# Constants in two transfers, bias tables later, transposes ahead of values, in a two-part transformer kernel on one Trainium2 core

## The edit

The change has four parts. The constants come in two transfers: identity and ones (256 columns) first, as before ahead of the memory, and the other 1104 columns behind weight blocks 0 and 1, ahead of x, with a semaphore of their own. PE waits for it ahead of the key rotation, the first use of any of them. The six bounce transfers, with the wait for the zeros, move from behind x to behind the copies of the rotated key. In the neighbourhood attention PE does the transposes of step s-2 ahead of the values of step s-3.

```diff
@@ tensor @@
         opening(7)
         pe.wait_ge("krg")
+        pe.wait_ge("consts_in")
         pe.matmul(P[7][64:96, :], cst("perm96")[64:96, 64:96], E0.KR[64:96, :], True, True).then_inc("krot")
...
         for s in range(35):
             if s < 32:
                 neighbour_scores(s)
+            if 2 <= s < 34:
+                neighbour_transposes(s - 2)
             if s >= 3:
                 neighbour_values(s - 3)
-            if 2 <= s < 34:
-                neighbour_transposes(s - 2)
@@ sync @@
-        sp.dma_start(CST[:, :], A["cst"]).then_inc(s_first)
+        sp.dma_start(CST[:, 0:256], A["cst"][:, 0:256]).then_inc(s_first)
         sp.dma_start(K0.MIN[0][:, :], A["mem"][0, 0:128, :]).then_inc(s_first)
         sp.dma_start(K0.MIN[1][:, :], A["mem"][0, 128:256, :]).then_inc(s_first, "mem_in")
         sp.dma_start(VEC[:, :], A["vec"]).then_inc(s_vecs, "vec_in")
         stream(1)
+        sp.dma_start(CST[:, 256:CN], A["cst"][:, 256:CN]).then_inc(s_rest, "consts_in")
         for i in range(4):
             sp.dma_start(K0.XIN[i][:, :], A["x"][0, 128 * i:128 * i + 128, :]).then_inc(s_x, "x_in", i)
-        sp.wait_ge("zeros")
-        b = A["bounce"]
-        (six transfers into the bounce buffer)
         before(U.mla_kv)
...
                 ins.then_inc(s_kr, "kr_in")
+        sp.wait_ge("zeros")
+        b = A["bounce"]
+        (the same six transfers)
         sp.wait_ge("qf", 7)
```

More of the change, by code:

```diff
@@ L196, in program @@
     s_first = sem("consts_mem_landed")
+    s_rest = sem("consts_rest_landed")
     s_vecs, s_x = sem("vectors_landed"), sem("x_landed")
@@ L3078, in sync @@
                 ins.then_inc(s_kr, "kr_in")
+        sp.wait_ge("zeros")
+        b = A["bounce"]
+        sp.dma_start(b[0:128].rearrange("(a n) -> a n", a=1), ZB[0:1, :]).then_inc(s_bounce)
+        sp.dma_start(b[128 + RPB:256 + RPB].rearrange("(a n) -> a n", a=1), ZB[0:1, :]).then_inc(s_bounce)
+        for h in range(0, 16, 4):
+            sp.dma_start(b[128 + 29760 * h:128 + 29760 * (h + 4)].rearrange("(h c n) -> h c n", h=4, c=64),
+                         bass.AP(A["na_rpb"].tensor, 465 * h, [[465, 4], [0, 64], [1, 465]])).then_inc(s_bounce, "bounce", h)
         sp.wait_ge("qf", 7)
```

## The program it belongs to

```python
# first_block
mkv = (rms_norm(mem, mem_tok_norm_g) @ w_mem_kv)       # 256 memory tokens -> keys, values
mem_k = rms_norm(mkv[:, :, 0], mem_k_g);  mem_v = mkv[:, :, 1]
for i in range(2):
    h = rms_norm(x, mix_norm_g[i])
    if i == 0:
        u = h @ w_in_e                                 # pool mixer | query | key-value | rotary key
        x = x + concat([pool_mixer(u), mla_mixer(u)]) @ w_out_e
    else:
        q, k, v = split(h @ w_qkv_o)                   # 16 heads of 64
        x = x + neighbourhood_attention(q, k, v, rpb) @ w_out_o
    x = x + memory_cross_attention(rms_norm(x, g), mem_k, mem_v, w_q, q_g, w_o)
    x = x + squared_relu_mlp(rms_norm(x, g), w1, w2)
# second_block: two layers of gated linear attention and MLP on x and a context of 256 tokens
```

## The kernel as it stood

| | before |
|---|---|
| median of 3 runs | 3441.83 us (3441.31 to 3444.06) |
| profiled execution | 3441.64 us, span 3439.8 us |
| PE busy | 3323.8 us, 97% |
| PE weight load busy | 2647.6 us, 77% |
| DVE busy | 1926.4 us, 56% |
| ACT busy | 1259.7 us, 37% |
| POOL busy | 230.3 us, 7% |
| mean DMA rate | 92 GB/s |

### One profiled run, no edit

How to read it: one execution, slowest core, us unless ns; L and a number is a source line. 1 busy time by engine, 2 the same in 40 slices (tenths; PEclk the granted TensorE clock), 3 DMA queues, 4 the chain that set the end, 5 groups by cost and what they waited for, 6 DMA issues and landing times.

```text
span 3439.8 us, 42053 instructions
## 1 busy us (share of the span) xinstructions
PE 3323.8 (97%) x17426; PEld 2647.6 (77%) x17426; DVE 1926.4 (56%) x3403; ACT 1259.7 (37%) x2209; POOL 230.3 (7%) x319
## 2 busy tenths in 40 slices
PE   7989999999999999999999899999999999899999
PEld 6747677887867678877897568888888887568887
DVE  5564578886764578886125675333335336664344
ACT  4453433334463433334112434332233213343333
POOL 1200000001050000000000001000001000000000
PEclk9999999999999999999999999999999999999999
DMA  5302145542212145553311021121111411113321
GB/s 179 103 24 86 38 159 168 174 165 87 85 49 80 43 159 180 175 164 102 118 59 45 19 76 62 58 66 62 62 62 65 134 62 44 56 61 98 98 92 68
DMA packets 210011, 317.00 MB, mean 92 GB/s; under 512 B 5304, under 2 KB 154426, under 8 KB 208540
## 3 DMA queue, kind: packets, MB, share of 16 engines
q1 hardware_dynamic: 194012, 243.00, 22.0%
q0 software_dynamic: 15808, 71.31, 6.1%
HBM read 300.66 MB, written 14.49 MB: 92 GB/s over the span
## 4 chain that ended last, share of the span: by engine, by line
PE 88%; DVE 7%; ACT 4%; DMA 1%; issue 1%; SPq 0%; ACTq 0%; DVEq 0%
PE ps L94 87%; ACT t L100 4%; DVE t L115 3%; DVE t L107 2%; PE ps L97 1%; DVE t L111 0%; DMA t<-in_w_mem_kv 0%; DVE t L121 0%; DVE ps L115 0%; DVE t L124 0%; DMA t<-in_w_in 0%; DVE ps L107 0%; DMA t<-in_mem 0%; DVE t L131 0%; DVE t L118 0%
## 5 line engine op out<-in xcount | busy, mean ns | idle before, releaser
L94 PE MATMUL ps<-t,t 128*128 128x512 f32 (+6 forms) x17008 | 3275.9, 362 | 88.8 <-DVE t L115 41.2
L94 PEld LDWEIGHTS ps<-t,t 128*128 128x128 f32 (+3 forms) x17008 | 2599.3, 186 | 740.6 <-issue 145.7
L100 ACT ACTIVATE t<-t 128x1024 fp32r<-128x1024 f32 (+5 forms) x1164 | 821.6, 738 | 1096.5 <-PE ps L94 852.8
L107 DVE TENSOR_TENSOR t<-t,t 128x1024 fp32r<-128x1024 f32 (+4 forms) x751 | 703.3, 968 | 584.7 <-ACT t L100 580.9
L100 ACT ACTIVATE t<-ps 128x512 f32<-128x512 f32 (+6 forms) x498 | 239.5, 508 | 738.5 <-PE ps L94 704.5
L115 DVE SCALAR_TENSOR_TENSOR t<-t,t,t 128x256 f32<-128x256 f32 (+2 forms) x919 | 433.7, 532 | 17.2 <-ACT t L100 10.8
L107 DVE TENSOR_TENSOR t<-ps,t 128x512 f32<-128x512 f32 (+5 forms) x309 | 190.7, 635 | 210.9 <-PE ps L94 170.7
L115 DVE SCALAR_TENSOR_TENSOR t<-ps,t,t 128x512 f32<-128x512 f32 (+2 forms) x252 | 155.0, 661 | 243.4 <-PE ps L94 223.3
L107 POOL TENSOR_TENSOR t<-t,t 128x64 f32<-128x64 f32 (+2 forms) x213 | 148.0, 719 | 1689.1 <-ACT t L100 1685.5
L100 ACT ACTIVATE t<-t,t 128x256 f32<-128x256 f32 (+4 forms) x272 | 143.4, 551 | 177.6 <-DVE t L107 127.3
L118 DVE COPY t<-ps 128x512 f32<-128x512 f32 (+4 forms) x108 | 49.4, 492 | 212.3 <-PE ps L94 202.4
(11 more groups left out here) (36 smaller groups left out, 256.6 us busy)
## 6 DMA issues: line engine op xcount, KB each, us to landing
t<-in_w_ff SPq DMA_DIRECT2D x64, 1024.0 KB, 5.4
t<-in_w_mlp SPq DMA_DIRECT2D x64, 1024.0 KB, 5.4
t<-in_ada_w POOLq DMA_DIRECT2D x48, 1024.0 KB, 5.9
t<-in_w_in SPq DMA_DIRECT2D x30, 1024.0 KB, 5.3
t<-in_w_qkv_o SPq DMA_DIRECT2D x12, 1024.0 KB, 5.1
t<-in_w_mem_kv SPq DMA_DIRECT2D x8, 1024.0 KB, 7.3
t<-in_w_mem_q SPq DMA_DIRECT2D x8, 1024.0 KB, 5.0
t<-in_w_mem_o SPq DMA_DIRECT2D x8, 1024.0 KB, 5.0
```

What stands on the lines that cost most here:

```text
L94: return Issued(self, self.e and self.e.matmul(o, l, r, start=start, stop=stop, skip_group_check=True))
L100: return Issued(self, self.e and self.e.activation(o, i, f, **kw))
L107: return Issued(self, self.e and self.e.tensor_tensor(o, a, b, op))
```

## Forecast, written ahead of the run

PE was taken as the bound, with 88% of the last-ending chain, so only its idle time or waits in rings could yield. Terms 1.5 + 7.2 + 2.9 + 0 + 4.9 = 16.5 us gave 3425 us, range 3420 to 3432.

## Measured

New time over old: 0.9949, so faster.

The changed kernel takes 3423.87 us as a median of 5 runs (3421.85 to 3429.16), against 3442.03 us of the kernel before on the same chip (5 runs, 3441.31 to 3444.06). The ratio is 0.9949 with a 95% interval of 0.9935 to 0.9964, so the gain is 18.2 us or 0.5%. The forecast was 3425. The profiled execution took 3423.09 us.

A forecast was written before the change was run, and what follows sets the result against it.

The forecast's parts named there:

- (a): Opening: constants in two transfers let the memory land and PE's first transposes start earlier; 1.5 us, bounds 0 to 3.3.
- (b): Opening: bounce copies moved later let weight block 2 land sooner, so PE goes on at 39.1 instead of 46.3; 7.2 us.
- The clock: Block after PE's pause: granted clock 1.00 makes it 7.7 us instead of 10.6; 2.9 us, bounds 0 to 2.9.
- The rival that the clock stays low: Block after the pause: clock stays at 0.71, or ACT and DVE take PE's place; 3428 us, 13 in 100.
- (c): First layer's attention: bounce copies ahead of the w_out_e loads cost 0 us, with cover of some 80 us.
- (d): Neighbourhood attention: transposes ahead of values cut the step from 2.03 to 1.925 us; 4.9 us, bounds -1.5 to 5.7.
- one in each two steps: Neighbourhood attention before: short PE waits on ACT of 0.17, 0.26 and 0.17 us, read as occurring every second step.
- the ring of the values: Neighbourhood attention, new order: DVE, ACT, values and scores take 3.46 us per two steps, under PE's 3.85 us.
- The first rival: Neighbourhood attention: transposes wait for divided probabilities and hold the values, so reordering gives nothing; 3430 us, 14 in 100.
- the third (no earlier memory): Opening: memory lands no earlier, through a transfer's fixed part or the split's cost; 3426.5 us, 10 in 100.
- the one that block 2 is still late: Opening: x's loads fill the queues, so weight block 2 still arrives late; 6.4 us left, 3435 us, 4 in 100.
- The slower one: Bounce drain ahead of w_out_e delays the output projection; slower than before past 123 us, 3445 at 126; 2 in 100.

The follow-up runs named there:

- the filled pause: Kernel before with eight extra 128x512 products on PE, changing no result, in its wait for weight block 2: 3436.69 us in one execution.
- the distance experiment: Changed kernel with the bounce copies behind the wait for the queries, directly ahead of the w_out_e loads: 3425.26 us in one execution.
- the kernel with late values: Old order with values of step s-4 instead of s-3: on the kernel before 3441.12 us, on the changed kernel 3420.50 us median.

## Review

### Why the prediction was right, step by step

**(a) Constants split: 1.5 forecast, 2.0 measured in this pair of executions.** The mechanism was right. The size depends on the executions compared: the first transposes start at 6.16, 6.62, 6.35, 6.39, 6.42 and 6.45 us in the six traces with the split and at 8.16, 8.20, 8.04, 7.92 and 8.15 in the five without, 1.7 us apart on average. I had divided the 565,000 bytes by the steady rate of 389 GB/s; 1.7 us is 332 GB/s, and the queues of the kernel before moved 337 GB/s from 2 to 8.12 us, when its memory had landed. So the bytes at the start move slower than in the stretch that I took the rate from. The rule that I weighed against it, to join small transfers (the Trainium skill, "DMA: Bandwidth & Descriptors", section "Rules for kernel authors"), names transfers under 64 KB. The parts here are 128 and 552 KB, so it did not bear on this edit, and I gave it too much weight. The memory waited for bytes and not for a fixed part. That x stays hidden was right: PE's first projection waits for DVE and not for x. The split alone (0.65 us of 1.8 got through to the third block) shows that this term hung on (b), which the prediction did not say.

**(b) Block 2: 7.2 forecast, 9.27 - 1.99 = 7.28 measured.** The pause after it was 0.25 us, given as 0.3. **The clock: 2.9 forecast, 12.17 - 9.27 = 2.9 measured** (the fourth block against the third), and the filled pause shows the cause. That the size is right to a tenth is luck in part, since that price was 1.4 to 2.9 us between executions. The windows of the changed kernel for the third and fourth block answer to the earlier trace rows:

```profile
37.00:44.70 7.70, 7.47 (x60) 7.13 (x60) 5.98 (x9) 5.13 (x9) 2.61 (x2) 1.00 0.28 99
44.80:52.50 7.70, 7.45 (x61) 7.11 (x61) 7.15 (x12) 5.09 (x9) 4.18 (x3) 1.00 0.47 140
```

At clock 1.00 ACT and DVE keep up, and the step of 7.7 us that I took over from the next block held. The rival that the clock stays low falls. With it falls, for this place, the rule that brief idle times can make the clock swing (the Trainium skill, "TensorE: Matmul & The Clock Gate", section "A second HAM failure mode: psum-queue depth-cycling"): PE idles 0.25 us ahead of each block, and the clock is 1.00.

The prediction says that a bounce copy "of small pieces" holds the queues at 93 GB/s. The small pieces are not what makes it slow, by the windows of the kernel before. While the copies run alone, and while x comes in (columns as in the earlier trace rows):

```profile
18.80:26.00 7.20, 3.10 (x14) 3.13 (x15) 6.75 (x16) 2.27 (x7) 0.00 (x0) 0.70 0.26 93
10.00:18.00 8.00, 6.25 (x25) 3.89 (x23) 2.12 (x4) 5.82 (x14) 0.00 (x0) 1.00 1.06 386
```

The rate falls to a quarter, and so does the share of the DMA engines that are busy, from 1.06 to 0.26. The busy engines move as much as before: at a share of 1 it would be 93 / 0.26 = 358 GB/s here and 386 / 1.06 = 364 there. By this estimate the work of some four of the 16 engines did the copies. Each of the four copies has four heads as its outermost dimension, which fits, but no run changed its shape. So a rival cure stayed untested, to spread the same copies over all engines where they stood.

**(c) The bounce copies in their new place: 0 forecast.** Right, and by the distance experiment with all 24 us to spare. The rate in the changed kernel, 39 us from 136 us in slices of 0.975 us, answers to the earlier trace rows:

```profile
GB/s 200 81 57 61 53 57 116 99 99 92 93 92 95 93 92 92 93 93 93 93 92 93 92 95 196 308 293 266 381 382 292 62 3 0 0 8 0 0 0 17
```

The 93 GB/s end after 24 slices, at 159.4 us, 1.1 us into the loads issued at 158.31; the prediction had given 1 us.

**(d) The loop: 4.9 forecast, 7.3 measured.** The mechanism was right, and the work of a step was mis-sized. The work of a step was taken as 1.925 us, by subtracting the idle times that the rows show from the period. Four steps of work are 7.26 us, 1.815 a step, where nothing waits (the kernel with late values), and the changed kernel takes 1.857. What failed is the reading "one in each two steps": the values waited in every step. They start 0.05 us behind the end of ACT's copy at 986.17, 988.26, 990.23 and 992.37 alike, and of the 0.87 us of waiting in a period the rows show 0.43, because the modelled end of the matrix products before covers the rest.

By the starts of the values, the 28 steps from the first took 1028.83 - 972.09 = 56.74 us before and 1011.53 - 959.86 = 51.67 now, so 5.1 us where 2.9 were forecast. The loop's start gave nothing of the 0.5 us counted: the first values stand 5.3 us behind the first scores in both. The chain of waits of the changed kernel has the start of the last values:

```profile
1015.19 20.01 PE ps L94 x98
```

So the end, from the 29th values on, took 1034.70 - 1028.83 = 5.87 us before and 1015.19 - 1011.53 = 3.66 now: 2.2 us where 1.5 were counted.

The prediction also says that the ring of the values (PE, DVE, ACT) would close in less than PE's work, and that if anything took its place it would be that of the transposes. The latter shows as 0.17 us on DVE's line 111 at the loop's end and nowhere inside. What is left inside is the old wait, once in four steps. PE's and ACT's timelines of the changed kernel:

```profile
985.00 0.70 PE L97 MATMUL ps<-t,t 128*128 128x128 f32 x4
985.74 1.29 PE L94 MATMUL ps<-t,t 128*64 128x128 f32 x12
```

```profile
985.12 0.57 ACT L100 ACTIVATE t<-ps 128x512 f32<-128x512 f32 x1
```

The values start at 985.74, again 0.05 us behind the end of ACT's copy (985.69) and 0.74 behind the transposes, where the next step has 987.55 - 986.97 = 0.58. This 0.16 us is the whole difference between 7.43 and 7.26, and it has gone in the kernel with late values.

**The sum.** 2.0 + 7.3 + 2.9 + 0 + 7.3 = 19.5 us, against 16.5 forecast and 18.5 between the two spans. The last 1.0 us went behind the loop, and SP's rows tell where. Before, then the changed kernel:

```profile
1098.27 80.65 SPq L140 DMA_DIRECT2D t<-in_w_mem_o  x4
1191.88 112.39 SPq L140 DMA_DIRECT2D t<-in_w_ff  x11
```

```profile
1078.75 81.93 SPq L140 DMA_DIRECT2D t<-in_w_mem_o  x4
1173.63 112.39 SPq L140 DMA_DIRECT2D t<-in_w_ff  x11
```

The changed kernel is 19.5 us ahead at the first of these and 18.3 at the second. Between 1110 and 1150 us the mean granted clock is 0.96 in both, but the low level lies elsewhere. In the kernel before it fell on twelve products that stand ahead of a wait for DVE (4.54 us, then a wait of 1.47); in the changed kernel these took 3.25 us, the wait was 2.76, so nothing was gained, and sixteen products behind it took 6.72 us instead of 5.73. The second trace of the changed kernel lost nothing there (1079.26 and 1172.87, both 19.0 us ahead). So 18.2 us of medians rests on mechanisms for 19.5 and has the clock's play of some us upon it. That the forecast of 3425 came within 1.1 us of the median is luck in part: its terms were 3.0 us too small together, most of it in (d), and more than 1 us was then lost again. The first rival (transposes hold the values, 3430) and the third (no earlier memory) fall by the rows above, and so does the one that block 2 is still late. The slower one was 80 us away.

### What to carry to other kernels

Look at what stands in a queue between two urgent transfers. One slow copy that nobody needs for 800 us cost a wait of 7.5 us and then 1.4 to 2.9 us by the low clock, and gains ahead of such a wait are lost in it until it goes. In a ring of engines, take the consumer's instruction one place further from its producer; where a buffer allows it, a whole step of distance does more than a swap within the step. And take PE's work of a step from start to start between instructions that surely don't wait, not from the period less the shown idle times. Where a transfer is slow, compare its rate with the share of the DMA engines that are busy before its small pieces are blamed.

### What the hardware showed that I had not expected

- A matrix product's shown duration hides short waits behind it: four steps of the loop held 0.87 us of waiting and showed 0.43. The changed order gave 5.1 us over 28 steps where the shown idle times had promised 2.9.
- The bounce copies kept the DMA engines busy for a share of 0.26 at 93 GB/s, against 1.06 at 386 GB/s under x's loads: the rate fell with the share, as if four of the 16 worked at their usual rate.
- The issue of the four bounce copies took 15.4 to 15.9 us behind x's loads and 10.1 us behind an empty queue. SP's issue time thus depends on what stands in the queues ahead.
- Which short idle times bring the low clock differs from one execution to the next: the 1.96 us wait ahead of the first layer's projections was followed by a clock of 1.00 in the windows of the kernels before and after, and by 0.91 over 20 us in the kernel with the copies alone and four others. Executions of one kernel lie up to 7 us apart, the longer ones at a lower mean clock; that is as much as the largest single term measured here.
- Where the low clock falls matters as much as how long it lasts: with a mean of 0.96 from 1110 to 1150 us in both kernels, the changed one was 1.3 us slower in this stretch, because there it fell behind a wait and not ahead of it.
